# Sixteen mixing-gate blocks multiplied between the steps of two attentions

## The chip, the cores and the metric

The kernel runs on all 8 cores of one Trainium2 chip, the same program on each. The time is device microseconds of the slowest core, and the figure compared is the median over several executions. Each core has TensorE (PE, matrix products into PSUM), VectorE (DVE), ScalarE (ACT), GpSimd (POOL) and a queue engine (SP), which run their own instruction lists in order and wait for each other on semaphores.

## What is computed

One decoder layer: a modulated RMS norm, one wide projection, two attentions over the same input, and a merge. Cut to what matters here:

```python
h = _rms(x) * (1 + scale) + shift
q_a, k_a, v_a, gate_a, q_b, k_b, v_b, f_b, gate_b, m_a, m_b = split(h @ w_in)
o_a = diff_attn(q_a, k_a, v_a)            # 4 heads, two score maps each
o_b = forgetting_attn(q_b, k_b, v_b, F)   # 8 heads, F = cumsum(log_sigmoid(f_b + b_f))
y_a = (rms(o_a) * g * silu(gate_a)) @ w_out_a
y_b = (o_b * silu(gate_b)) @ w_out_b
y = (sigmoid(m_a) * y_a + sigmoid(m_b) * y_b) @ w_o      # m_a, m_b: 1024 columns each
out = x + gate_res * y
```

## The kernel before

Each core owns 256 of the 2048 prompt rows and 4 sampled rows (260 rows, `ROWS`), and computes keys and values of all 2048 positions for itself. A float32 operand is split into a high part that float32r holds and a low rest, and a product is made of three matmuls (high by high, high by low, low by high; `split_product`). The stages follow one another with a barrier between them:

1. `own_rows`: projection of the core's own rows. After the queries come 24 gate blocks of 128 columns (6 chunks of `GATES` with 4 blocks each; `NBLK` = 24): 8 of `gate_a` and `gate_b`, which get a silu, and 16 of `m_a` and `m_b`, which get a sigmoid. A block is 24 matmuls, 128x128 by 260 columns, into `own_g`. The weights of the chunks are loaded by SP, copied to the high part by ACT (L547) and to the low part by DVE (L552). GpSimd's queue stores each block to the scratch tensor `gates` (L538).
2. `keys_and_values` for A, then `attention_a`, then `keys_and_values` for B, then `attention_b`.
3. `sample` (attention of the 4 sampled rows over cached pages, which GpSimd gathers during attention B), and `merge`, which loads the 16 mixing blocks back as `mixes` (L2004) and multiplies.

The attentions are written out as steps. In attention A `STEPS` is 32: 24 score pieces (6 a head), and behind them with a delay of 8 steps 24 groups of "turn" (four transposes of probabilities) and "values" (their product with v). In attention B `STEPS` is 54: 6 steps a head, 3 of them with a score piece, and the turn and values groups 6 steps later. Of the 6 groups of a head the first four (wide) hold two key tiles for both query tiles, the last two (single) four key tiles for one query tile. In step n TensorE does the scores of the next piece, turn n+1, and values n; DVE computes the score's bias and minimum, then the low part of the probabilities (`low`); ACT the exponentials and the high part (`high`). The barrier of a values group is `p_low` from DVE.

The values products take both parts of the probabilities in one matmul (`both`, 2x256 or 2x128 columns), accumulate in `acc` with two slots by head parity, and DVE adds the two halves of a slot with a `reduce_sum` (`take` in A, `summed` in B).

In attention B the forget row of a head (`f_row`, 1 MB, broadcast to 128 partitions) is in one buffer. It is used by DVE for one score piece and by GpSimd, which adds the mask for the other two (L1608, two instructions a head). SP loads the next row when both are done with it. GpSimd issues three gathers of cache pages behind each mask pair (L1597).

Of the kernel before, what the change touches and what calls it, by code (L numbers as in the profile page):

```python
# [16 lines left out]
P = 128  # L17
F32 = mybir.dt.float32
# [139 lines left out]
def persistent(k, ctx):  # L158
# [10 lines left out]
    k.f_rows = dram("f_rows", [HB, SEQ])  # L169
# [131 lines left out]
class Heads:  # L301
# [5 lines left out]
    def __init__(self, k, ctx, tag, sampled, room=None):  # L307
        sb, ps, sem = tools(k, ctx, tag)
        self.k, self.sampled = k, sampled
# [77 lines left out]
    def turn(self, pe, n):  # L387
# [7 lines left out]
        else:  # L395
            for u in range(U):
                last = tr(self.turned_ps[:, u, :], self.normed[:, u, :, :].rearrange("p c d -> p (c d)"), self.k.ident[:])
# [44 lines left out]
def own_rows(k, ctx):  # L442
# [16 lines left out]
    CHUNKS = [C_QA, C_QB] + GATES  # L459
# [9 lines left out]
    S = sems(sem, "w_high w_low pair_done block_done sig_done gate_done stored q_stored "  # L469
# [3 lines left out]
    STORES_AT = (7 * KD, 7 * KD + 1)  # L473
    raw_in = [sem(f"raw_in{i}") for i in range(RAW)]
    out_in = [sem(f"out_in{i}") for i in range(OUTS)]
    NBLK = 4 * len(GATES)
# [8 lines left out]
    with nc.Block() as block:  # L485
        @block.sync
        def _(sp):
# [26 lines left out]
            for x in range(FIRST, NCH * KD):  # L514
                if x in STORES_AT:
                    store_queries(STORES_AT.index(x))
                load_w(x)
            sp.wait_ge(S["q_stored"], 128)
# [223 lines left out]

def key_buffers(k, ctx):
# [33 lines left out]
def keys_and_values(k, r):  # L777
# [7 lines left out]
    with ExitStack() as ctx:  # L785
# [7 lines left out]
        H = Heads(k, ctx, f"kvk{r}", (0,), room)  # L793
        H.out_stored = [lasting(k, f"keys{r}{b}") for b in range(2)]
# [512 lines left out]
def score_piece(k, pe_mm, out, q, u, piece):  # L1307
    qt, k0, n = piece
    rows = slice(qt * P, (qt + 1) * P)
    for c in range(0, n, 512):  # L1310
        cols = slice(k0 + c, k0 + c + 512)
        pe_mm(out[:, c:c + 512], q[:, u % HA, u // HA, HI, rows], k.keys[:, u, cols], start=True, stop=False, skip_group_check=True)
        last = pe_mm(out[:, c:c + 512], q[:, u % HA, u // HA, LO, rows], k.keys[:, u, cols], start=False, stop=True, skip_group_check=True)
# [17 lines left out]

def attention_a(k):
# [3 lines left out]
    with ExitStack() as ctx:  # L1336
# [6 lines left out]
        s_ps, t_ps, acc = ps("s", [P, 2, 1024]), ps("t", [P, 2, 512]), ps("acc", [P, 2, 2, OWN])  # L1343
# [12 lines left out]
        with nc.Block() as block:  # L1356
            @block.sync
            def _(sp):
                load_v(sp, 0)
                for n in range(2, HA):  # L1360
                    load_queries(k, sp, 0, n)
                load_v(sp, 1)
                for kt in range(RAW):
                    load_weights(k, sp, 1, kt)
                sp.wait_ge(S["top_done"], JOBS * HA)
                for j in range(2):
                    load_x(k, sp, 1, j)

            @block.gpsimd
            def _(pool):  # L1370
                clear_retired(k)

            @block.scalar
            def _(act):
# [24 lines left out]
                for n in range(STEPS):  # L1399
                    if n >= DELAY:  # L1400
                        high(*divmod(n - DELAY, NG_))
                    if 1 <= n <= JOBS * HA:
                        exponentials((n - 1) // JOBS, *order[(n - 1) % JOBS])
# [871 lines left out]
```

## Time and profile before

| what | value |
|---|---|
| median of 3 runs | 962.11 us (961.98 to 971.26) |
| the profiled execution | 957.73 us, span of its slowest core (core 3) 955.9 us |
| spans of the 8 cores | 933.3 to 955.9 us |
| PE, DVE, ACT, POOL busy | 800.0, 558.8, 344.0, 219.9 us |
| the 16 mixing blocks in `own_rows` | 134 to 185 us of the span |
| attention A | 423.7 to 508.5 us |
| attention B | 740 to 848.8 us |
| merge | 889 to 955.9 us |

The profiled execution took 957.73 us, 4.4 us less than the median of the runs. Stage limits are starts and ends of instructions in the trace of core 3, in us from the start of its span. Matmuls overlap in the records, so what a matmul costs is the distance between starts, and the busy time of PE is more than that.

### The profile page before, as it was taken

To read this page: it belongs to the slowest core of one execution; us is meant where nothing else is said; L and a number is where in the kernel's file an instruction comes from. 1 tells how busy PE (TensorE), PEld (TensorE's weight loads), DVE (VectorE), ACT (ScalarE), POOL (GpSimd) and SP (SyncE) were. 2 spreads that over 40 slices of the span, in tenths; PEclk is the share of its full clock that TensorE was granted. 3 is DMA by queue.
4 is the path that set the end of the run, shared out by engine and by line. 5 is a ranking of instruction groups with operands and counts; after the bars stand their busy time and mean duration, and the time that the engine had idled before them with its cause. 6 is when DMAs were issued, how large, how long until landed. Compare 5 with 4: busy or idle time off the path is not lost. (4 is left out here: it accounts for less than half of the span.)

```text
span 955.9 us, 11799 instructions; the slowest of 8 cores (933.3 to 955.9 us)
## 1 busy us (share of the span) xinstructions
PE 800.0 (84%) x4493; PEld 649.1 (68%) x4493; DVE 558.8 (58%) x891; ACT 344.0 (36%) x565; POOL 219.9 (23%) x176
## 2 busy tenths in 40 slices
PE   1688699759999999977777999999994787768698
PEld 0156699736877778855665799999994566553598
DVE  0277544145746666648877476666654577765574
ACT  1155344243423333226545232222222455633031
POOL 0022111124222223210003322222221656400200
PEclk9688799969999999988978999999997799978699
DMA  8893398183555564249343033333324876631641
GB/s 228 245 289 95 82 223 220 40 265 107 164 173 162 160 178 151 93 143 281 89 132 89 23 97 97 94 95 94 94 78 132 240 216 216 210 123 66 212 145 46
DMA packets 108489, 140.64 MB, mean 147 GB/s; under 512 B 7148, under 2 KB 82428, under 8 KB 106256
## 3 DMA queue, kind: packets, MB, share of 16 engines
q1 hardware_dynamic: 84624, 121.76, 42.9%
q10 hardware_dynamic: 21248, 10.71, 4.1%
q0 software_dynamic: 2560, 7.41, 2.3%
q8 instruction: 36, 0.59, 0.3%
q14 instruction: 21, 0.17, 0.1%
HBM read 112.42 MB, written 27.44 MB: 146 GB/s over the span
## 5 line engine op out<-in xcount | busy, mean ns | idle before, releaser
L203 PE MATMUL kv_v<-kv_w_hi,key_h_room 128*128 128x512 f32 (+2 forms) x768 | 183.4, 325 | 1.1 <-DVE kv_v_full L1092 1.1
L203 PE MATMUL kv_k<-kv_w_hi,key_h_room 128*128 128x512 f32 x512 | 173.1, 405 | 1.4 <-DVE key_h_room L1069 1.4
L203 PEld LDWEIGHTS kv_v<-kv_w_hi,key_h_room 128*128 128x128 f32 x768 | 129.3, 189 | 12.7 <-issue 1.2
L203 PE MATMUL kv_v<-kv_w_lo,key_h_room 128*128 128x512 f32 (+2 forms) x384 | 123.4, 321 | 0.0
L203 PEld LDWEIGHTS kv_k<-kv_w_hi,key_h_room 128*128 128x128 f32 x512 | 98.1, 192 | 29.6 <-issue 4.5
L366 POOL TENSOR_TENSOR kvk_rstd<-kvk_rstd,keep_neg_half 128x8 f32<-128x8 f32 (+1 forms) x34 | 57.7, 1696 | 250.6 <-DVE kvk_rstd L361 250.6
L203 PE MATMUL kv_k<-kv_w_lo,key_h_room 128*128 128x512 f32 x256 | 102.6, 401 | 0.0
L1069 DVE TENSOR_TENSOR key_h_room<-key_x_room,key_h_room 128x1024 fp32r<-128x1024 f32 x32 | 42.9, 1339 | 61.9 <-ACT key_h_room L985 61.9
L203 PEld LDWEIGHTS kv_v<-kv_w_lo,key_h_room 128*128 128x128 f32 x384 | 72.8, 189 | 5.6
L991 ACT ACTIVATE kv_v_row<-kv_v_full 128x512 fp32r<-128x512 f32 x32 | 20.2, 631 | 154.3 <-DVE kv_v_full L1092 113.5
L203 PE MATMUL own_g<-own_h_hi,own_w_hi 128*128 128x260 f32 x192 | 57.8, 301 | 10.1 <-DVE own_w_lo L552 6.0
L552 DVE TENSOR_TENSOR own_w_lo<-own_raw,own_w_hi 128x512 fp32r<-128x512 f32 x64 | 44.4, 739 | 23.6 <-ACT own_w_hi L547 23.0
L203 PE MATMUL own_g<-own_h_lo,own_w_hi 128*128 128x260 f32 x192 | 57.1, 297 | 0.0
L1065 DVE TENSOR_TENSOR key_x_room<-key_x_room,keep_modT 128x1024 f32<-128x1024 f32 x32 | 40.1, 1255 | 28.4 <-DMA key_x_room<-in_xT_keys 28.0
L203 PE MATMUL own_g<-own_h_hi,own_w_lo 128*128 128x260 f32 x192 | 56.7, 295 | 0.0
L350 ACT ACTIVATE weights_raw<-weights_raw 128x512 f32<-128x512 f32 x32 | 20.2, 633 | 101.2 <-DVE weights_raw L345 101.2
L203 PEld LDWEIGHTS kv_k<-kv_w_lo,key_h_room 128*128 128x128 f32 x256 | 49.3, 193 | 10.4
L408 POOL TENSOR_TENSOR weights_raw<-weights_raw,keep_gain_rows 16x512 f32<-16x512 f32 (+1 forms) x34 | 45.4, 1335 | 46.8 <-DVE weights_raw L379 45.2
L1734 PE MATMUL attb_acc<-attb_p_parts,attb_v 128*128 128x256 f32 (+1 forms) x128 | 36.6, 389 | 22.1 <-DVE attb_p_parts L1679 22.0
L203 PEld LDWEIGHTS own_g<-own_h_hi,own_w_hi 128*128 128x128 f32 x192 | 38.9, 203 | 11.1 <-DVE own_w_lo L552 6.7
L1102 DVE SCALAR_TENSOR_TENSOR key_keys<-kvk_heads_turned,keep_gains,key_keys 64x1024 fp32r<-64x1024 f32 x32 | 41.3, 1291 | 8.4 <-ACT key_keys L995 5.4
L379 DVE TENSOR_TENSOR weights_raw<-weights_raw,kvk_rstd 128x1024 f32<-128x1024 f32 x32 | 39.2, 1225 | 10.2 <-POOL kvk_rstd L366 10.0
(303 smaller groups left out, 1657.8 us busy)
## 6 DMA issues: line engine op xcount, KB each, us to landing
own_raw<-in_w_in SPq DMA_DIRECT2D x64, 256.0 KB, 7.6
key_x_room<-in_xT_keys SPq DMA_DIRECT2D x32, 512.0 KB, 5.5
scratch_values<-kv_v_row SPq DMA_DIRECT2D x32, 512.0 KB, 3.3
own_raw<-in_w_ada SPq DMA_DIRECT2D x8, 1024.0 KB, 10.9
key_x_room<-in_x_keys SPq DMA_DIRECT2D x16, 512.0 KB, 5.6
key_x_room<-scratch_f_rows SPq DMA_DIRECT2D x8, 1024.0 KB, 7.7
attb_v<-scratch_values ACTq DMA_DIRECT2D x6, 1024.0 KB
weights_raw<-in_w_in SPq DMA_DIRECT2D x8, 516.0 KB, 6.1
```

The source lines that it names most:

```text
L203: ins = k.nc.tensor.matmul(out, left(lp, kt), right(rp, kt), start=first and n == 0, stop=last and n == len(terms) - 1, skip_group_check=True)
L350: self.k.nc.scalar.activation(self.sq[:], self.z[:], ACT.Square).then_inc(self.S["squared"], 1)
L366: self.k.nc.gpsimd.tensor_tensor(self.rstd[0:pn, :], self.rstd[0:pn, :], self.k.neg_half[0:pn, 0:U], ALU.pow).then_inc(self.S["rstd_done"], 1)
L379: ins = self.k.nc.vector.tensor_tensor(self.normed[:], z.unsqueeze(2).to_broadcast([P, U, 2, DH]), r.unsqueeze(3).to_broadcast([P, U, 2, D ...
L408: self.k.nc.gpsimd.tensor_tensor(self.out[0:rows, n % 2, :, :], rows_in, gain, ALU.mult).then_inc(self.S["gained"], 1)
L552: nc.vector.tensor_tensor(w[c % 2][LO][:, kt, :], raw[:, x % RAW, :], w[c % 2][HI][:, kt, :].bitcast(F32), ALU.subtract).then_inc(S["w_low ...
L991: a.activation(v_part[HI], v_like(j), ACT.Copy).then_inc(S["v_high"], 1)
L1065: v.tensor_tensor(tile, tile, k.modT[:, KD:2 * KD, 0:1].to_broadcast([P, KD, P]), ALU.mult).then_inc(S["modulated"], 1)
L1069: v.tensor_tensor(h[j % 2][LO][:], x[:, j % XR, :, :], h[j % 2][HI][:].bitcast(F32), ALU.subtract).then_inc(S["h_low"], 1)
L1102: v.scalar_tensor_tensor(dst, H.turned_ps[DH:P], k.gains[DH:P, G_K[r]:G_K[r] + 1], dst.bitcast(F32), ALU.mult, ALU.subtract).then_inc(H.S[ ...
L1734: last = mm(acc[:, h % 2, :, rows], v_parts[h % 2][:, kt, :], p_parts[:, n % 2, :, cols], start=kt == 0, stop=kt == TILES - 1, skip_group_ ...
```

## The change

The projection keeps only the first 8 gate blocks, and stores the projected input `h_own` in both parts (2 MB) to a scratch tensor `h_kept`. The stores of the queries move behind the weight loads. A class `Mixes` makes the 16 mixing blocks in the attentions, 6 in A and 10 in B: SP loads a block's weights (512 KB, in pieces of 512 bytes) into one buffer, ACT copies the high part, GpSimd subtracts for the low part, TensorE multiplies a third or a quarter of the block in each of 3 or 4 steps, ACT copies the raw sum out of PSUM, and GpSimd's queue stores it. `h_kept` is loaded back over the keys of heads whose scores are done. To free a bank of PSUM, `acc` has one slot: the values products go part by part, 256 or 128 columns wide, and the next head's first values group waits until the sum was taken. In B ACT now reads `acc` directly. The merge applies the sigmoid to the loaded blocks, half of them at a time, and ACT waits for the load first. Keys are placed in another order (`key_place`), so that finished heads lie together.

```diff
-    CHUNKS = [C_QA, C_QB] + GATES
+    CHUNKS = [C_QA, C_QB] + GATES[:2]
...
+            sp.wait_ge(R.S["low_done"], 3)
+            for part in (HI, LO):
+                sp.dma_start(k.h_kept[:, part * KD:(part + 1) * KD, :], h_own[part][:].bitcast(F32)).then_inc(S["h_stored"], 16)
+            for b in range(2):
+                store_queries(b)
...
+class Mixes:
+    def load(self, sp, i):
+        if i:
+            sp.wait_ge(self.S["mix_low"], i)
+        c = C_M + (self.first + i) * P
+        sp.dma_start(self.raw, self.k.t["w_in"].rearrange("(a p) c -> p a c", p=P)[:, :, c:c + P]).then_inc(self.S["mix_raw_in"], 16)
+    def high(self, act, i):
+        act.wait_ge(self.S["mix_raw_in"], 16 * (i + 1))
+        if i >= 2:
+            act.wait_ge(self.S["mix_block"], i - 1)
+        self.k.nc.scalar.activation(self.parts[i % 2][HI], self.raw, ACT.Copy).then_inc(self.S["mix_high"], 1)
+    def low(self, pool, i):
+        pool.wait_ge(self.S["mix_high"], i + 1)
+        self.k.nc.gpsimd.tensor_tensor(self.parts[i % 2][LO], self.raw, self.parts[i % 2][HI].bitcast(F32), ALU.subtract).then_inc(self.S["mix_low"], 1)
+    def product(self, pe, n):
...
+            if n == self.start[i]:
+                pe.wait_ge(self.S["mix_rows_in"], 32)
+                pe.wait_ge(self.S["mix_low"], i + 1)
...
@@ attention_a @@
+        M = Mixes(k, sem, 0, 14, [3] * MIXES_A, shaped(k.w_raw[:, 0, 0:D], (KD, P)), last_row, outs, ps("mix", [P, 512])[:, 0:ROWS])
-                        mm(out, v_hi[:, kt, :], both, start=kt == 0, stop=False, skip_group_check=True)
-                        if rows.start == 0:
-                            last = mm(out[:, HI, :], v_lo[:, kt, :], both[:, HI, :], start=False, stop=False, skip_group_check=True)
-                        else:
-                            last = mm(out, v_lo[:, kt, :], both, start=False, stop=kt == TILES - 1, skip_group_check=True)
+                        mm(out, v_hi[:, kt, :], p_hi, start=kt == 0, stop=False, skip_group_check=True)
+                        mm(out, v_hi[:, kt, :], p_lo, start=False, stop=False, skip_group_check=True)
+                        last = mm(out, v_lo[:, kt, :], p_hi, start=False, stop=kt == TILES - 1, skip_group_check=True)
...
@@ attention_b, and its program on SP @@
+        M = Mixes(k, sem, MIXES_A, 18, [4, 4, 3, 4, 3, 4, 3, 4, 3, 4], shaped(k.row_room, (KD, P)), last_row[:], outs, ps("mix", [P, 512])[:, 0:ROWS])
                 for h in range(2, HB):
                     load_f(h)
+                    for i in range(1, M.n):
+                        if (M.start[i - 1] - 1) // NG_ + 1 == h:
+                            M.load(sp, i)
...
@@ attention_b, GpSimd @@
+                for n in range(STEPS):
+                    h, g = divmod(n, NG_)
+                    if g == 2 and h + 1 < HB:
+                        mask_rows(h + 1)
+                    if g == 3:
+                        for cache, page in gathers[PER_HEAD * h:PER_HEAD * (h + 1)]:
+                            gather(cache, page)
+                    if n + 2 in M.start:
+                        M.low(pool, M.start.index(n + 2))
+                    if n in M.end:
+                        M.store(pool, M.end.index(n))
...
@@ attention_b, ScalarE, ahead of the step's exponentials and of shifted @@
+                    if n + 2 in M.start:
+                        i = M.start.index(n + 2)
...
+                        M.high(act, i)
...
@@ merge, ScalarE @@
+                act.wait_ge(S["mixes_in"], 16)
+                for half in range(2):
+                    for kt in range(4 * half, 4 * half + 4):
+                        u_high(kt)
+                    part = mixes[:, NBK * half:NBK * (half + 1), :]
+                    a.activation(part, part, ACT.Sigmoid).then_inc(S["mixed"], 1)
```

Block i of attention B starts at step 18, 22, 26, 29, 33, 36, 40, 43, 47 and 50; its `high` and `low` stand two steps earlier.

The order of instructions shows what stands in line at two places. The first is GpSimd in attention B, from the mask of head 1 on. Before:

```order
L1608 TENSOR_TENSOR attb_masked<-key_x_room,attb_mask 128x1024 x2
L1597 DMA cache_pages<-in_cache_a_k,attb_index 128x512 x2
L1597 DMA cache_pages<-in_cache_b_k,attb_index 128x512
L1608 TENSOR_TENSOR attb_masked<-key_x_room,attb_mask 128x1024 x2
L1597 DMA cache_pages<-in_cache_b_k,attb_index 128x512 x3
```

And now, the same place (L1724 is the mask, L1712 a gather, L1379 the low part of a mixing block's weights, L1406 the store of a block):

```order
L1724 TENSOR_TENSOR attb_masked<-key_x_room,attb_mask 128x1024 x2
L1712 DMA cache_pages<-in_cache_a_k,attb_index 128x512 x2
L1712 DMA cache_pages<-in_cache_b_k,attb_index 128x512
L1379 TENSOR_TENSOR key_keys<-key_x_room,key_keys 128x1024
L1724 TENSOR_TENSOR attb_masked<-key_x_room,attb_mask 128x1024 x2
L1379 TENSOR_TENSOR key_keys<-key_x_room,key_keys 128x1024
L1712 DMA cache_pages<-in_cache_b_k,attb_index 128x512 x3
L1406 DMA scratch_gates<-attb_outs 128x260
L1379 TENSOR_TENSOR key_keys<-key_x_room,key_keys 128x1024
```

The weights' low part of a block now stands behind the mask of the next head and, in the first block, behind three gathers.

The second is TensorE in attention B at step 18, the first with a mixing block (`attb_s` are scores, `attb_t` a turn, `attb_acc` values). Before:

```order
L1312 MATMUL attb_s<-key_keys,key_h_room 128x512
L1313 MATMUL attb_s<-key_keys,key_h_room 128x512
L1312 MATMUL attb_s<-key_keys,key_h_room 128x512
L1313 MATMUL attb_s<-key_keys,key_h_room 128x512
L1321 MATMUL attb_t<-keep_ident,attb_e 128x128 x4
L1734 MATMUL attb_acc<-attb_p_parts,attb_v 128x512 x2
L1312 MATMUL attb_s<-key_keys,key_h_room 128x512
```

And now, with the two single groups of the head before ahead of it:

```order
L1330 MATMUL attb_t<-keep_ident,attb_e 128x128 x4
L1863 MATMUL attb_acc<-attb_p_parts,attb_v 128x128 x8
L1321 MATMUL attb_s<-key_keys,key_h_room 128x512
L1322 MATMUL attb_s<-key_keys,key_h_room 128x512
L1321 MATMUL attb_s<-key_keys,key_h_room 128x512
L1322 MATMUL attb_s<-key_keys,key_h_room 128x512
L1330 MATMUL attb_t<-keep_ident,attb_e 128x128 x4
L203 MATMUL attb_mix<-key_keys 128x260 x6
L1863 MATMUL attb_acc<-attb_p_parts,attb_v 128x256 x4
```

Six matmuls of a block stand between the turn and the values of the step, and the values are more and narrower matmuls.

## Rows read from the trace of the kernel before

**Rows 1.** Busy time by stretch (window: its length, then each engine's busy time and count).

```profile
core 3: us, PE busy (x) PEld busy (x) DVE busy (x) ACT busy (x) POOL busy (x), PEclk, DMA share, GB/s
134.50:185.60 51.10, 47.81 (x380) 47.20 (x378) 15.84 (x25) 18.55 (x40) 8.63 (x16) 0.97 0.63 158
...
462.00:508.50 46.50, 37.24 (x202) 30.79 (x201) 33.21 (x57) 22.11 (x39) 0.00 (x0) 0.88 0.40 114
...
764.30:848.80 84.50, 64.12 (x351) 49.11 (x349) 60.09 (x101) 48.04 (x86) 39.05 (x26) 0.98 0.57 182
```

**Rows 2.** ScalarE's timeline, projection stage (start, length, instruction, idle before).

```profile
133.97 0.39 ACT L601 ACTIVATE own_sig<-own_g 128x260 f32<-128x260 f32 x1 [1.47 <-PE own_g L203]
...
164.94 0.39 ACT L604 ACTIVATE own_out<-own_g 128x260 f32<-128x260 f32 x1 [1.47 <-PE own_g L203]
...
185.24 0.39 ACT L604 ACTIVATE own_out<-own_g 128x260 f32<-128x260 f32 x1 [2.51 <-PE own_g L203]
```

**Rows 3.** TensorE's timeline, attention A.

```profile
448.53 0.40 PE L1312 MATMUL atta_s<-key_keys,key_h_room 128*128 128x512 f32 x1
...
450.61 0.40 PE L1312 MATMUL atta_s<-key_keys,key_h_room 128*128 128x512 f32 x1
...
457.28 0.66 PE L1321 MATMUL atta_t<-keep_ident,atta_e 128*128 128x128 f32 x4 [1.18 <-DVE atta_e L1443]
460.22 0.58 PE L1498 MATMUL atta_acc<-atta_p_parts,atta_v_hi 128*128 128x256 f32 x1 [2.29 <-DVE atta_p_parts L1448]
```

**Rows 4.** TensorE's timeline, end of attention A.

```profile
502.21 0.60 PE L1321 MATMUL atta_t<-keep_ident,atta_e 128*128 128x128 f32 x4
...
503.82 0.60 PE L1321 MATMUL atta_t<-keep_ident,atta_e 128*128 128x128 f32 x4
```

**Rows 5.** TensorE's timeline, attention B.

```profile
785.73 0.39 PE L1312 MATMUL attb_s<-key_keys,key_h_room 128*128 128x512 f32 x1
...
786.65 0.60 PE L1321 MATMUL attb_t<-keep_ident,attb_e 128*128 128x128 f32 x4
...
788.66 0.74 PE L1734 MATMUL attb_acc<-attb_p_parts,attb_v 128*128 128x256 f32 x4
789.24 0.60 PE L1321 MATMUL attb_t<-keep_ident,attb_e 128*128 128x128 f32 x4
```

**Rows 6.** GpSimd's timeline, attention B.

```profile
764.31 4.25 POOL L1608 TENSOR_TENSOR attb_masked<-key_x_room,attb_mask 128x1024 f32<-128x1024 f32 x2 [4.13 <-DMA key_x_room<-scratch_f_rows]
...
778.32 4.23 POOL L1608 TENSOR_TENSOR attb_masked<-key_x_room,attb_mask 128x1024 f32<-128x1024 f32 x2 [6.21 <-DMA key_x_room<-scratch_f_rows]
782.69 0.97 POOL L1597 DMA_INDIRECT cache_pages<-in_cache_b_k,attb_index  x1
783.93 0.94 POOL L1597 DMA_INDIRECT cache_pages<-in_cache_b_k,attb_index  x1 [0.27 <-issue]
...
791.21 4.25 POOL L1608 TENSOR_TENSOR attb_masked<-key_x_room,attb_mask 128x1024 f32<-128x1024 f32 x2 [5.12 <-DMA key_x_room<-scratch_f_rows]
```

**Rows 7.** Groups of instructions by line and shape (busy us, mean ns, idle before).

```profile
L955 POOL TENSOR_TENSOR kv_w_lo<-weights_raw,kv_w_hi 128x1024 fp32r<-128x1024 f32 x3 | 7.4, 2459 | 22.1 <-ACT kv_w_hi L972 22.1
```

**Rows 8.** DMA issues on the page (KB each, median us to landing).

```profile
key_x_room<-in_xT_keys SPq DMA_DIRECT2D x32, 512.0 KB, 5.5
...
key_x_room<-scratch_f_rows SPq DMA_DIRECT2D x8, 1024.0 KB, 7.7
```

**Rows 9.** Waits in attention B (engine, line, releaser: total us, times, longest).

```profile
PE attb_acc L1734 <- DVE attb_p_parts L1679: 22.0, 29, 2.9
...
DVE attb_e L1670 <- DMA key_x_room<-scratch_f_rows: 14.0, 6, 5.8
```

**Rows 10.** Timeline of the merge's start.

```profile
895.06 6.74 PE L2138 MATMUL mrg_banks<-key_x_room 128*128 128x128 f32 x24 [5.40 <-DVE key_x_room L2063]
...
898.74 0.76 ACT L2032 ACTIVATE key_h_room<-keep_oT 128x260 fp32r<-128x260 f32 x2 [9.82 <-DVE keep_oT L2080]
```

**Rows 11.** DMA issues in the merge's first 17 us.

```profile
mrg_mixes<-scratch_gates SPq DMA_DIRECT2D x1, 2080.0 KB, 15.0
```

More of the change, by code:

```diff
@@ L1371, in _ @@
                 clear_retired(k)
+                M.low(pool, 0)
+                M.low(pool, 1)
+                for i in range(M.n):
+                    M.store(pool, i)
+                    if i + 2 < M.n:
+                        M.low(pool, i + 2)
+                M.await_stores(pool)
             @block.scalar
@@ L1452, in take @@
                     dve.wait_ge(S["pv_done"], NG_ * (h + 1))
-                    v.reduce_sum(k.oT[:, h, 0:OWN], acc[:, h % 2, :, :].rearrange("p s q -> p q s"), AX.X).then_inc(S["taken"], 1)
+                    v.tensor_copy(k.oT[:, h, 0:OWN], acc).then_inc(S["taken"], 1)
                 dve.wait_ge(k.dist_in, 16)
                 for n in range(STEPS):
+                    if n >= DELAY + NG_ and (n - DELAY) % NG_ == 0:
+                        take((n - DELAY) // NG_ - 1)
                     if n < JOBS * HA:
@@ L1588, in _ @@
                     load_queries(k, sp, 1, n)
+                sp.wait_ge(S["mask_made"], 1)
+                M.load(sp, 0)
+                sp.wait_ge(S["s_done"], 2 * JOBS)
+                M.load_rows(sp)
                 for h in range(2, HB):
                     load_f(h)
+                    for i in range(1, M.n):
+                        if (M.start[i - 1] - 1) // NG_ + 1 == h:
+                            M.load(sp, i)
+                for i in range(1, M.n):
+                    if (M.start[i - 1] - 1) // NG_ + 1 >= HB:
+                        M.load(sp, i)
             @block.gpsimd
@@ L1602, in _, with mask_rows @@
                 pool.wait_ge(S["mask_made"], 1)
-                for h in range(HB):
+                def mask_rows(h):
                     pool.wait_ge(f_in, 16 * (h + 1))
@@ L1643, in _ @@
                         high(*divmod(n - DELAY, NG_))
+                    if n in M.end:
+                        M.copy(act, M.end.index(n))
+                    if n + 2 in M.start:
+                        i = M.start.index(n + 2)
+                        if i < 2:
+                            act.wait_ge(S["s_done"], (3 + i) * JOBS)
+                        M.high(act, i)
                     h, g = divmod(n, NG_)
@@ L1729, in values @@
                         pe.wait_ge(v_in[h % 2], 16 * (h // 2 + 1))
-                        if h >= 2:
-                            pe.wait_ge(S["summed"], h - 1)
+                        if h:
+                            pe.wait_ge(S["placed"], h)
                     pe.wait_ge(S["p_low"], n + 1)
                     for kt, cols, rows in group_products(g):
-                        last = mm(acc[:, h % 2, :, rows], v_parts[h % 2][:, kt, :], p_parts[:, n % 2, :, cols], start=kt == 0, stop=kt == TILES - 1,
-                                  skip_group_check=True)
+                        for part in (HI, LO):
+                            last = mm(acc[:, rows], v_parts[h % 2][:, kt, :], p_parts[:, n % 2, part, cols], start=kt == 0 and part == HI,
+                                      stop=kt == TILES - 1 and part == LO, skip_group_check=True)
                     last.then_inc(S["pv_done"], 1)
```

134 lines of the change are left out of this document (90 added, 44 removed).

## The prediction

> **What bounds the kernel now.** I read the busy time by stretch first, since an average over stages says nothing of a change that takes work out of one and puts it into two others. In 134.5 to 185.6 us TensorE is busy for 47.8 of 51.1 us at clock 0.97 [rows 1]: the sixteen blocks leave no room. ScalarE's timeline gives their pace: its copies at 164.94 and 185.24 are seven blocks apart, so 2.90 us a block [rows 2], or 0.121 us for each of its 24 matmuls. In attention A from 462 on TensorE is busy 37.2 of 46.5 us, in attention B from 764.3 on 64.1 of 84.5 us [rows 1]; records overlap, so the free time is more than the rest. The question is what sets the pace of these two stages and whether the new work fits the holes.
>
> In A a wide step repeats in 2.08 us (448.53 to 450.61, the same first score matmul, no wait in the rows) [rows 3]: TensorE itself is the bound there. Holes come once a head, where the turn waits 1.18 us for DVE's difference and the next values 2.29 us [rows 3]. At the end, without scores, a step takes 1.61 us [rows 4]. In B the bound is another. The mask pairs of GpSimd start at 764.31, 778.32 and 791.21, the last two 12.9 us apart, each after a wait for the forget row [rows 6]: 4.23 us of mask, then SP may load the next row, which lands some 8.6 us later (791.21 less 778.32 less 4.23; median 7.7 [rows 8]). DVE waits for the row 14.0 us in 6 heads, and TensorE for DVE's low part 22.0 us [rows 9]. A head of 12.9 us is one turn of this loop.
>
> **What is taken away.** The seventh and eighth gate block are as before. ScalarE's last operation on them is at 133.97, on the last mixing block at 185.24 [rows 2]: 51.3 us. The stage then ends with a store's landing, as before. The stores of queries and `h_own` (6 MB) run beside the gate blocks, and I cost them at nothing; with that cover gone they would cost 2 MB at the 158 GB/s of [rows 1], 13 us. I take **-51 us**.
>
> **Narrow values products.** Single groups had 256 columns in one matmul, and now have 128. Four of 256 columns take 0.58 us (788.66 to 789.24 [rows 5]), which is what a wide group now is; with two of 512 it was about the same. No row has a float32r product of 128 columns. From below: half of 0.12, 0.06 us. From above: the merge's L2138 makes its 12 float32 products as 24 records in 6.74 us at the half clock [rows 10], 0.28 us a record-pair at the full one. I take 0.20, nearer the only other 128-column product that isn't a transpose. A single group in A (12 instead of 8 matmuls, 2.4 us for 0.97) costs 1.4 us more, one in B (8 for 4, 1.6 for 0.58) 1.0.
>
> The row shows only ends of a range. The Trainium skill (TensorE: Matmul & The Clock Gate, "Back-to-back issue gap") puts a warm matmul of 128 columns at about 56 ns, which speaks for the lower end; by it attention A would end 8 us sooner than I reckon and B, where TensorE mostly waits, some 3, and the sum would be about 11 us less. No row here shows it for float32r.
>
> **Attention A.** TensorE gets 6 x 2.90 = 17.4 us in steps 14 to 31, 0.97 a step. Eight wide steps are already full: +7.7. Four wide steps at the end of 1.61 us have work of 0.4 turn, 0.7 values, 0.97 mix = 2.1 and less latency: +0.5 each, +2. The six single steps have a hole (1.18 + 2.29) in every second: half of 6 x 0.97, +3. The eight single groups, half hidden in those holes: +5.6. `acc` has one slot: DVE must do `take` ahead of its next score, and waits for the values group; in the rows DVE goes on at once. About 1 us in each of 3 heads: +3. Sum **+21 us**, from +11 (narrow at 0.06, holes filled) to +28.
> ScalarE's `high` waits for a load. Its loop is 1.05 high, 2.46 GpSimd [rows 7], 0.5 issue, 5.5 landing (the row of `xT_keys` has the same size and the same pieces [rows 8]), 9.6 us a block with semaphores. Three steps of 3.05 us are 9.2, so it costs little here.
>
> **Attention B.** If only TensorE counted: a score step has 0.92 scores (785.73 to 786.65 [rows 5]), 0.4 turn, 0.72 mix, 0.5 values = 2.5, one without scores 1.6, with a single group 2.7; a head 3 x 2.5 + 1.6 + 2 x 2.7 = 14.5 us in place of 12.9. But GpSimd is in line. Its order in a head is mask, three gathers (1.24 us each, 782.69 to 783.93 [rows 6]), and `low` of each block in between, 2.46 us. TensorE waits for `low` in the middle of a step, with its values behind it, and behind these DVE's `place` and next scores. I follow the times from the arrival of head 2's row = 0:
> - Row 3 arrives at 12.9, mask to 17.1, gathers to 20.9, `low` of block 0 to 23.4. TensorE is at step 18 at about 12. It waits **11 us**.
> - SP has block 1's load ahead of row 4, and it waits for this `low`. So row 4 comes at 33, mask to 37.2, `low` to 39.8. TensorE is at step 22 at 31.6: **8 us**.
> - Block 2 (52) has no wait of its own, but ScalarE waits for its load with `shifted` behind: 2 us. Block 3 stands behind mask 5, whose second half needs step 27's score, and three gathers: 64.9 for 58.7, **6 us**.
> - Block 4 at 75.6 by its load. Block 5 behind row 6 (79.5), mask and gathers: 90.5 for 83.5, **7 us**. Block 6: row 7 is behind block 6's load and comes at 100; 106.8 for 98.7, **8 us**.
> - Blocks 7 to 9 go at the pace of load, high and low: 117, 128, 138. The last steps end at 147.
> Before, this stretch was 764.3 to 848.8, 84.5 us. That is +62.5. Before it, SP has 2 MB of rows and 0.5 MB of weights ahead of row 2: 2.5 MB at the 182 GB/s of [rows 1] are 14 us if nothing overlaps and none if the engines have room for it: +5. Sum **+67 us**, from +40 (the waits half as long) to +80 (the load ahead at 14 us, and landings some us later).
>
> **Merge.** ScalarE now waits for the mixes before its first copy. They land 15.0 us after issue at 889.8 [rows 11], 904.8; the copy was at 898.74 [rows 10], and TensorE was busy with the spreads to 901.7. +3 to +6, **+4 us**. The two sigmoids (2080 columns, about 2 us each) lie beside TensorE's products.
>
> **Sum.** 957.7 - 51 + 21 + 67 + 4 = 998.8 for the profiled execution. The median of the runs lies 4.4 us above it, and I put the same on: **1003 us**.
>
> **Rivals.**
> *GpSimd keeps up.* The gathers and masks turn out to be out of the way of `low` (the row arrives earlier, because the steps are longer than 12.9 us a head). Then B grows by TensorE's 14.5 for 12.9 in six heads, 10 us, and 5 for the load ahead, and 5 for `acc`: 957.7 - 51 + 21 + 20 + 4, plus 4.4 = 956. For it: steps get longer, the loop doesn't. Against it: the loop's mask is what `low` stands behind, by program.
> *The holes take it all* (the other side). One mechanism: TensorE's 22.0 us of waits in B and the holes in A are filled by the blocks, and narrow products cost 0.06. A +11, B 29 - 22 = +7, no wait for `low`: 957.7 - 51 + 11 + 7 + 4 + 4.4 = 933. It decides by whether `low` is done when TensorE comes to step 18; the order puts it 11 us late.
> *Worse transport.* Each 512 KB load lands in 10 us in place of 5.5 (the loads of values and rows of 1 MB are beside it; B's engines were 0.57 busy at 182 GB/s [rows 1]). The five blocks that go by the loads cost 4.5 us more each in B, and A 6: 1003 + 22 + 6 = 1031 at most.
> *The change doesn't bring what it says.* The stage still ends late on the stores at 13 us: 1016.
>
> **How the numbers follow.** My forecast 0.62 (975 to 1018); GpSimd keeps up 0.15 (948 to 974); holes take it all 0.08 (925 to 948); worse transport 0.12 and late stores 0.03. The range 960 to 1020 takes in most of the first two. A measurement of this kernel can tell about 1% from no change, 9.6 us: faster than 952.5 is the holes' case and part of the second, 0.11; within 952.5 to 971.7 the rest of it and the forecast's edge, 0.14; slower 0.75.
>
> **What would show it.** In the profile after: no `own_g` beyond 135 us, and the next stage 51 us sooner. `attb_mix` waiting for GpSimd's `low` (L1379) in blocks 0, 1, 3, 5, 6, over 30 us in all; the longest first. Attention B of about 180 us, A of about 106. Row loads of the forget rows issued right after a `low`. The products of 128 columns 0.2 us apart. The first high copy of the merge at the landing of the mixes. It would be wrong if `attb_mix` waits for nothing, or if the narrow products are cheap and the masks never stand ahead of a needed `low`.

## The result and the profile after

The changed kernel takes 986.83 us (median of 4 runs, 985.92 to 988.02), the kernel before 962.82 on the same chip (4 runs). The ratio is 1.0245, with a 95% interval of 1.0209 to 1.0280: slower. The profiled execution took 988.02 us, the one before 957.73. Some executions of each kernel show the cores of one die at a lower granted clock and take some per cent longer; the times and ratios in this document leave them out.

The stages, in the profiled execution, from the first to the last product of each (in the merge, of its banks); medians of the 8 cores, us:

| | before | changed | difference |
|---|---|---|---|
| start of attention A | 420.4 | 370.3 | -50.1 |
| attention A | 84.7 | 103.2 | +18.5 |
| end of A to start of B | 231.6 | 233.4 | +1.8 |
| attention B | 106.0 | 162.1 | +56.1 |
| end of B to first merge product | 41.4 | 43.2 | +1.8 |
| merge | 58.9 | 63.1 | +4.2 |

How far such stage times can be trusted shows in kernels that share a stage: with the same code of A (the changed kernel and the experiments e2 to e6, e9, e10 and e12 below) it took 100.4 to 103.2 us, with the same code of B and no block (e1, e7, e8, e11) 101.2 to 102.7. A difference of 2 or 3 us between two such profiles says little by itself.

The next rows are all of the slowest core of the changed kernel, core 2, where B took 169.3 us. First the end of the projection on ScalarE's timeline, which answers to [rows 2]: the last operation on a gate block is at 132.22, for 185.24 before.

```profile
132.22 0.39 ACT L604 ACTIVATE own_sig<-own_g 128x260 f32<-128x260 f32 x1 [2.51 <-PE own_g L203]
```

Busy time by stretch, for [rows 1]: A from the first mixing block, then the whole of B. TensorE has 54.1 of 58 us in A. In B it has 126.4 of 169.3 at a granted clock of 0.82; the same view of the kernel before, over the whole of B, stands behind it with 81.5 of 106.6 at 0.92.

```profile
414.00:472.00 58.00, 54.12 (x386) 51.12 (x384) 34.64 (x58) 29.67 (x50) 15.63 (x10) 0.91 0.63 175
...
705.70:875.00 169.30, 126.40 (x783) 113.95 (x784) 68.35 (x113) 71.74 (x124) 81.85 (x55) 0.82 0.61 176
```

```profile
740.20:846.80 106.60, 81.54 (x415) 62.23 (x416) 71.29 (x120) 59.19 (x104) 53.36 (x36) 0.92 0.64 198
```

The waits in B, for [rows 9]. ScalarE's 31.7 us for raw weights is the new row to see: `high` stands in line with the exponentials and the copies of probabilities, and VectorE's wait for ScalarE is 70.0 us, for 16.6 before (the last row, from the kernel before). TensorE's idle time ahead of a mixing block is 7.5 us put down to GpSimd's `low` and 4.7 put down to "issue", which is `low` too, as its timeline shows below for the longer of the two: 12.2 us in all.

```profile
DVE attb_p_parts L1815 <- ACT attb_p_parts L1758: 70.0, 31, 9.5
ACT attb_p_parts L1758 <- PE attb_t L1330: 53.0, 25, 11.9
POOL attb_masked L1724 <- DMA key_x_room<-scratch_f_rows: 44.4, 6, 12.6
ACT key_keys L1375 <- DMA key_x_room<-in_w_in: 31.7, 9, 9.8
...
PE attb_mix L203 <- POOL key_keys L1379: 7.5, 2, 4.4
...
PE attb_mix L203 <- issue: 4.7, 2, 3.6
```

```profile
DVE attb_p_parts L1679 <- ACT attb_p_parts L1630: 16.6, 21, 1.6
```

GpSimd's timeline, for [rows 6], and below it SP's, show the arrival of row 2 (the mask at 738.51) and blocks 0 and 1. `low` of block 0 (755.15) stands behind a mask and three gathers, and behind a row that came late: row 2 was asked for behind the 2 MB of `h_kept` (722.03) and arrived at 738.5, 20.6 us after row 1.

```profile
738.51 4.22 POOL L1724 TENSOR_TENSOR attb_masked<-key_x_room,attb_mask 128x1024 f32<-128x1024 f32 x2 [12.58 <-DMA key_x_room<-scratch_f_rows]
...
747.31 4.23 POOL L1724 TENSOR_TENSOR attb_masked<-key_x_room,attb_mask 128x1024 f32<-128x1024 f32 x2 [0.96 <-DMA key_x_room<-scratch_f_rows]
751.68 0.96 POOL L1712 DMA_INDIRECT cache_pages<-in_cache_a_k,attb_index  x1
752.95 0.95 POOL L1712 DMA_INDIRECT cache_pages<-in_cache_a_k,attb_index  x1 [0.30 <-issue]
754.20 0.95 POOL L1712 DMA_INDIRECT cache_pages<-in_cache_b_k,attb_index  x1 [0.30 <-issue]
755.15 2.36 POOL L1379 TENSOR_TENSOR key_keys<-key_x_room,key_keys 128x1024 fp32r<-128x1024 f32 x1
768.49 4.22 POOL L1724 TENSOR_TENSOR attb_masked<-key_x_room,attb_mask 128x1024 f32<-128x1024 f32 x2 [10.98 <-DMA key_x_room<-scratch_f_rows]
772.68 2.34 POOL L1379 TENSOR_TENSOR key_keys<-key_x_room,key_keys 128x1024 fp32r<-128x1024 f32 x1
```

```profile
722.03 0.32 SPq L1362 DMA_DIRECT2D key_keys<-scratch_h_kept  x1
...
757.54 0.38 SPq L1369 DMA_DIRECT2D key_x_room<-in_w_in  x1
758.01 0.97 SPq L1645 DMA_DIRECT2D key_x_room<-scratch_f_rows  x1
775.04 0.38 SPq L1369 DMA_DIRECT2D key_x_room<-in_w_in  x1
```

SP asks for the next weights only when `low` is done (757.54), and for the next forget row behind them. ScalarE's timeline shows what that makes of the next two blocks: the weights asked for at 757.54 and 775.04 end its waits at 766.06 and 783.61, 8.5 and 8.6 us later.

```profile
766.06 1.06 ACT L1375 ACTIVATE key_keys<-key_x_room 128x1024 fp32r<-128x1024 f32 x1 [3.40 <-DMA key_x_room<-in_w_in]
...
783.61 1.06 ACT L1375 ACTIVATE key_keys<-key_x_room 128x1024 fp32r<-128x1024 f32 x1 [3.82 <-DMA key_x_room<-in_w_in]
```

TensorE's timeline, for [rows 5]: eight values products of 128 columns from 729.55 to 730.49, 0.118 us each, the weight loads of another such group, and the start of block 6, whose wait of 3.62 us ends when `low` does (838.33 and 2.33 us, 840.66).

```profile
729.55 1.11 PE L1863 MATMUL attb_acc<-attb_p_parts,attb_v 128*128 128x128 f32 x8
730.49 0.45 PE L1321 MATMUL attb_s<-key_keys,key_h_room 128*128 128x512 f32 x1
...
749.50 0.97 PEld L1863 LDWEIGHTS attb_acc<-attb_p_parts,attb_v 128*128 128x128 f32 x8 [0.74 <-DVE attb_p_parts L1815]
...
840.77 0.99 PE L203 MATMUL attb_mix<-key_keys 128*128 128x260 f32 x3 [3.62 <-issue]
```

The merge's start, for [rows 10 and 11]: ScalarE's first copy waits 13.84 us for the mixes, and the chain of waits that ended last goes through that load.

```profile
932.13 0.73 ACT L2162 ACTIVATE key_h_room<-keep_oT 128x260 fp32r<-128x260 f32 x2 [13.84 <-DMA mrg_mixes<-scratch_gates]
```

```profile
918.91 13.20 DMA mrg_mixes<-scratch_gates
932.13 0.43 ACT key_h_room L2162
```

### The profile page after: what moved, and what is told of

It is laid out like the page before. It is cut to its first block and busy times, and to the rows that moved or that the text cites. A ratio compares the mean times of both kernels' runs of the same rounds, so it can differ in the third digit from the quotient of the medians.

```text
span 986.2 us, 12142 instructions; the slowest of 8 cores (967.4 to 986.2 us)
## 1 busy us (share of the span) xinstructions
PE 814.5 (83%) x4685; PEld 674.4 (68%) x4685; DVE 540.2 (55%) x851; ACT 346.5 (35%) x552; POOL 260.4 (26%) x192
## 5 line engine op out<-in xcount | busy, mean ns | idle before, releaser
L1815 DVE TENSOR_TENSOR attb_p_parts<-attb_t,attb_p_parts 128x512 fp32r<-128x512 f32 x48 | 33.1, 689 | 70.8 <-ACT attb_p_parts L1758 70.0
L1863 PE MATMUL attb_acc<-attb_p_parts,attb_v 128*128 128x256 f32 (+1 forms) x256 | 43.5, 309 | 26.4 <-DVE attb_p_parts L1815 14.8
L1863 PEld LDWEIGHTS attb_acc<-attb_p_parts,attb_v 128*128 128x128 f32 x256 | 38.2, 217 | 29.6 <-DVE attb_p_parts L1815 15.2
L203 PE MATMUL attb_mix<-key_keys 128*128 128x260 f32 x230 | 42.1, 321 | 12.2 <-POOL key_keys L1379 7.5
L1724 POOL TENSOR_TENSOR attb_masked<-key_x_room,attb_mask 128x1024 f32<-128x1024 f32 x16 | 33.9, 2134 | 53.7 <-DMA key_x_room<-scratch_f_rows 44.4
L1758 ACT ACTIVATE attb_p_parts<-attb_t 128x512 fp32r<-128x512 f32 x48 | 28.4, 593 | 53.4 <-PE attb_t L1330 53.0
```

The lines of the kernel that those rows point to most:

```text
L203: ins = k.nc.tensor.matmul(out, left(lp, kt), right(rp, kt), start=first and n == 0, stop=last and n == len(terms) - 1, skip_group_check=True)
L1724: nc.gpsimd.tensor_tensor(masked[:, qt, :], f_row[:, qt * PIECE:(qt + 1) * PIECE], mask[:], ALU.add).then_inc(S["masked"], 1)
L1758: a.activation(p_parts[:, n % 2, HI, :], t_ps[:, n % 2, :], ACT.Copy).then_inc(S["p_high"], 1)
L1815: v.tensor_tensor(p_parts[:, n % 2, LO, :], t_ps[:, n % 2, :], p_parts[:, n % 2, HI, :].bitcast(F32), ALU.subtract).then_inc(S["p_low"], 1)
L1863: last = mm(acc[:, rows], v_parts[h % 2][:, kt, :], p_parts[:, n % 2, part, cols], start=kt == 0 and part == HI, stop=kt == TILES - 1 and ...
```

## The experiments

In the diffs and tables the runs have the numbers of their order: e1 the new sums, and so on to e12.

Four theories of B's growth stood at first: the single place for raw weights, GpSimd's order, TensorE's added products, and the new sums. The stage times below are medians of the 8 cores in the profiled execution of each kernel, so that one stage can be read apart from the others.

**The new sums alone** (on the kernel before).

```diff
-        acc = ps("acc", [P, 2, 2, OWN])
+        acc = ps("acc", [P, 512])[:, 0:OWN]          # in A and B; products part by part
-    mm(acc[:, h % 2, :, rows], v[...], p_parts[:, n % 2, :, cols], ...)
+    for part in (HI, LO): mm(acc[:, rows], v[...], p_parts[:, n % 2, part, cols], ...)
```

> The kernel before, with only the accumulators changed: one slot of 256 columns in place of two slots of two parts, so part-wise products of 256 and 128 columns, the take ahead of the scores in A, the sum of the parts left to the products in B. No gate block is moved. If the accumulators hold the attentions (TensorE waits for the take, VectorE for the moved half), this alone costs 4 us a head group in A and B, some 8 to 12 us in all: 971 to 975 us. If the loss lies in how the weights reach the products, as I think after reading the trace, it costs under 5 us: 962 to 967 us.

Two executions took 952.8 and 958.9 us, against a median of 962.5 before; too few for an interval, and shorter than either case had it. A took 88.8 us (84.7 before), B 101.2 (106.0). So the sums cost 4 us in A and gave 5 in B, where VectorE no longer adds the parts (8 instructions of 0.68 us and a step between ScalarE and them). In A TensorE's busy time is 4.2 us longer (medians of the 8 cores) and its idle time 0.7 us shorter: here the cost is the 64 more products.

**A second place for raw weights; `low` first on GpSimd; fewer products.** Three kernels, each the changed one with one edit in B:

```diff
+        raw_two = sb("raw_two", [P, KD, P])         # e2: raws[i % 2], loads a block earlier
-        outs = sb("outs", [P, 2, ROWS])
+        outs = sb("outs", [P, 1, ROWS])
```

```diff
+                    if n + 2 in M.start: M.low(pool, ...)      # e3: was behind both
                     if g == 2 and h + 1 < HB: mask_rows(h + 1)
-                    if g == 3: three gathers
+                    if g in (3, 4, 5): one gather
```

```diff
-                                 range(at, min(at + per, KD)), ...
+                                 [at], ...                     # e4: 108 of 240 products left in B
```

> The changed kernel, with a second place for the raw weights in attention B, so that the load of a block is queued one block earlier (paid for in room with one place for the copied sums in place of two). Theory 1, the single raw place holds B (ScalarE stands 31.7 us for landings): 20 to 30 us faster than the changed kernel, 957 to 967 us, and ScalarE's waits for the raw weights under 8 us. Theory 2, GpSimd's order holds it (the low part stands behind a mask and three gathers): 0 to 8 us faster, 979 to 987. Theory 3, TensorE's extra products hold it: within 3 us of 987.

> The changed kernel, with GpSimd's low part of a block ahead of the mask and the gathers of the same step, and one gather a step in place of three in a row. Theory 1 (the single raw place): 0 to 6 us faster, 981 to 987, since ScalarE still waits for the landing. Theory 2 (GpSimd's order): 12 to 20 us faster, 967 to 975, the wait of TensorE for the low part at blocks 0, 1, 3, 5 and 6 gone. Theory 3: within 3 us of 987.

> The changed kernel, with only one of the eight slices of each block's product made at each of its steps in attention B (9 to 12 of 24 products a block; these ten gate blocks come out incomplete, so the output isn't the reference's); loads, parts, copies and stores stay. Theory 3 (TensorE's own extra work holds B): some 13 products of about 0.13 us a block left out, 10 blocks: 15 to 17 us faster, 970 to 972. Theories 1 and 2 (the transport of the weights): within 5 us of 987, 982 to 987.

| | time, us | ratio to before | B, us (162.1 changed) |
|---|---|---|---|
| e2, second place | 980.82 | 1.0188 (1.0128 to 1.0247) | 156.9 |
| e3, `low` first | 975.84 | 1.0125 (1.0035 to 1.0214) | 150.7 |
| e4, fewer products | 986.47 | 1.0249 (1.0172 to 1.0326) | 160.0 |

Leaving out 132 products moved nothing that can be told from noise. Part of that is the clock: from step 18 on, where the blocks stand, the granted clock fell from 0.88 to 0.79, and TensorE's busy time by 5.8 us only (medians of the 8 cores), where 132 products at 0.122 are 16. Its idle time there stayed at 25 to 27 us, so the waits remain when the work goes. Both transport edits help in B (the interval of e2 overlaps that of the changed kernel, that of e3 only just), the order on GpSimd twice as much as the second place, and neither as much as its theory asked. In e2 the row of ScalarE's wait for raw weights is gone; in its place TensorE still waits for `low`, and ScalarE for the store that frees the one place for sums:

```profile
PE attb_mix L203 <- POOL key_keys L1381: 11.1, 2, 8.2
...
ACT attb_outs L1404 <- DMA scratch_gates<-attb_outs: 6.5, 3, 4.4
```

In e3 it is the other way: TensorE's wait for `low` is down to 1.2 us, and ScalarE still waits for weights.

```profile
ACT key_keys L1375 <- DMA key_x_room<-in_w_in: 20.7, 8, 6.3
...
PE attb_mix L203 <- POOL key_keys L1379: 1.2, 1, 1.2
```

**Both together, and no loads at all.** e5 is e2 with e3. In e6 the changed kernel loads raw weights in B once, and makes the other nine blocks from the first one's.

> The changed kernel, with both edits to the transport in attention B: the second place for the raw weights and the low part ahead of mask and gathers. Alone they took about 6 us (162 to 157 us for B) and 10 us (to 150) off. If transport holds B, they add up or better: B at 141 to 146 us, 966 to 971 us. If TensorE's busy time holds it (117 us at a granted clock of 0.89 with 20 us of start that no block can fill), B can't fall under 137, the stage stays over the 107 of before by 30, and the gain of the own stage is just paid back: 962 at best, not under the kernel before. If the two edits cured the same waits, 975 to 978.

> The changed kernel, with the loads of raw weights in attention B left out but for the first (nine blocks are then made from the first block's weights, so the output isn't the reference's); every part, product, copy and store stays. If the landings (ScalarE's 31.7 us and the forget rows' slower transport) hold B: B at 135 to 142 us, 960 to 967 us. If GpSimd's order does: 975 to 982, as waits of TensorE for the low part stay. If TensorE does: within 3 us of 987.

e5: 971.71 us, ratio 1.0106 (1.0054 to 1.0159), B 148.7. e6: 971.61, 1.0124 (1.0057 to 1.0191), B 144.7. Taking every load away gives B 17.4 us, the two edits 13.4: less than 5.2 and 11.4 together, since they free partly the same time. Both miss their best cases by some us and lie between the cases expected. Even without loads B stays 43 us over the 101.2 that it takes with the new sums and no block.

**Both, with few products** (3 of a block's 24).

```diff
+            if self.first and at + per < KD: continue
-                                 range(at, min(at + per, KD)), ...
+                                 [KD - 1], ...
```

> The kernel of both transport edits, with 3 of the 24 products of each of B's ten blocks left (the ten gate blocks come out incomplete, so the output isn't the reference's); loads, parts, copies and stores stay. If TensorE's own time is what is left of B's growth: 210 products at 0.13 us are 27 us of its 110, B falls from 148 to 120 to 128, 943 to 952 us. If transport is still what holds it: B within 5 us of 148, 967 to 972.

971.89 us, 1.0121 (1.0056 to 1.0186); B 142.1. With 210 products fewer B is only 6.6 us shorter than in e5. That refutes my view that TensorE's time was all that was left in e5. As in e4 the clock took part of the gain: from step 18 on it fell from 0.93 to 0.85, and the busy time from 90.4 to 76.2 us, 14 us for 210 products. The waits name another hold behind it: the single place for sums, which I had made to gain room.

```profile
ACT attb_outs L1406 <- DMA scratch_gates<-attb_outs: 21.9, 5, 6.8
...
PE attb_acc L1869 <- ACT attb_outs L1406: 17.8, 4, 6.4
```

**Kept rows later, the merge's wait moved** (on e5), **and two places for sums again** (on that).

```diff
-                M.load_rows(sp)                      # e10: ahead of load_f(2)
                 for h in range(2, HB):
                     load_f(h)
+                    if h == 2: M.load_rows(sp)
...
-                act.wait_ge(S["mixes_in"], 16)       # e10, merge
                 for half in range(2):
                     for kt in range(4 * half, 4 * half + 4): u_high(kt)
+                    if half == 0: act.wait_ge(S["mixes_in"], 16)
```

```diff
-        outs, o_moved = sb("outs", [P, 1, ROWS]), sb("o_moved", [P, 2, OWN])
+        outs, o_moved = sb("outs", [P, 2, ROWS]), sb("o_moved", [P, OWN])      # e12
```

> The kernel of both transport edits, with the 2 MB of kept rows loaded behind forget row 2, and in the merge ScalarE's wait for the mixes behind its first four key copies. Row 2 came 20.6 us after row 1, and VectorE stood 9 us for it. If the order of the two loads is what it costs: B 6 to 9 us shorter, 139 to 142. The merge: 2 to 3 us shorter, if the 13 us landing of the mixes held the copies; nothing if the gates' landing ahead of it holds them. In all 960 to 965. If the kept rows just come late for block 0 (needed by step 18), B stays at 146 to 150 and it is 968 to 971.

> The kernel of the run before last (second raw place, low part first, kept rows behind row 2, the merge's wait moved), with the two places for copied sums that the changed kernel has; the room comes from the moved halves of the heads, of which even and odd ones use different partitions. In the runs with one place ScalarE stood 16 to 22 us for the store of a block before it could copy the next, and TensorE 12 to 18 us for ScalarE. If this is the last of the transport's waits and not hidden by others: B falls from 144 by 8 to 12 us to 132 to 136, where TensorE's busy time (110 us and 20 of start) nearly fills it, 954 to 958 us in all. If other waits end last there anyway (ScalarE's and VectorE's own order), B stays within 4 us of 144: 962 to 965. In neither case is B within 20 us of the 106 of the kernel before.

e10: 964.29 us, 1.0053 (1.0025 to 1.0081). B 144.0, 4.7 less than e5, a little under what was expected, and VectorE's wait for rows falls from 19.6 to 9.0 us. The merge takes 59.1 us, for 63.1 in the changed kernel, 65.1 in e5 and 58.9 before: the wait for the mixes was the whole of its growth. e12: 963.68, 1.0059 (1.0031 to 1.0086); B 140.4, so two places gave only 3.6 us. The 16 to 22 us of waits for the store were mostly hidden by others. Of the whole row of repairs this is the end: B is 39 us over 101.2, and the kernel still isn't faster than before. Not every wait is gone, as TensorE still stands 3.4 us for `low` and 6.5 more ahead of a block's products:

```profile
PE attb_mix L203 <- issue: 6.5, 3, 4.1
```

The busy time of B on one core each, the sums alone (e1) and then e12, shows what is left. The first row of each is steps 0 to 17, which have no block, the second the rest:

```profile
742.30:773.50 31.20, 25.09 (x120) 20.05 (x121) 18.22 (x32) 15.09 (x26) 21.42 (x15) 0.76 0.74 227
773.50:843.50 70.00, 61.37 (x426) 52.15 (x424) 48.57 (x82) 43.23 (x79) 31.73 (x21) 1.00 0.62 200
```

```profile
707.50:742.40 34.90, 24.51 (x121) 19.71 (x122) 18.85 (x32) 15.05 (x26) 18.12 (x12) 0.85 0.93 269
742.40:844.80 102.40, 91.14 (x665) 85.14 (x664) 56.11 (x82) 56.58 (x99) 64.23 (x44) 0.93 0.66 199
```

Over the whole of B TensorE is busy 86.46 and 115.65 us, 29.2 us longer for 240 products (0.122 each, at a clock of 0.93 and 0.91), as much as they cost in the projection. Behind step 18 its idle time is 8.6 us without blocks and 11.3 with them, so the holes weren't filled, and even filled they could have hidden only some 9 us of the 29. By the medians of the 8 cores, of the 39 us 7 lie in steps 0 to 17 (29.2 us in e1, 36.2 in e12), where no block is multiplied but rows and weights are loaded, and 32 behind them, where busy time grows by 30 us and idle time by 3. That the products are most of what is left in e12 is argued from these rows: no run left them out with two places for sums.

**What beats both kernels.** e8 is the kernel before with the new sums in B alone. e7 makes four blocks in A, twelve in the projection, and uses the new sums in A and B. e11 is e7 with A's sums in one slot of two parts (wide products, `reduce_sum`) and the merge's wait moved as in e10.

```diff
-    CHUNKS = [C_QA, C_QB] + GATES[:2]
+    CHUNKS = [C_QA, C_QB] + GATES[:2] + GATES[3:]       # e7, e11
-MIXES_A = 6
+MIXES_A = 4                                          # and none in B
```

> The kernel before, with attention B's accumulators alone as in the changed kernel: one slot, products by part, the halves added straight from the accumulator. In the run with both accumulators B took 101 us against 106 and A 89 against 85. If these are two separate effects: 5 to 6 us under the kernel before, 956 to 958. If B's 5 us came only from what A's change did to the granted clock, within 2 us of it.

> Four blocks multiplied in attention A, twelve left in the own stage; attention B with its new sums (one slot, part-wise products) and no block; the merge as in the changed kernel. Own stage 4 x 3.2 = 13 us shorter; A 4 us longer by its accumulators and 4/6 of 14 us = 10 us by the blocks; B 5 us shorter; merge 2 to 4 us longer: 958 to 963, no change. If a block costs A nothing (holes take it), 948 to 952.

> The kernel with four blocks in A, with A's sums in one slot of two parts (wide products as in the kernel before, and the sum of the parts on VectorE), and the merge's wait moved as in the run above. If A's 4 us come from the 48 more and narrower products: A 3 to 4 us shorter than 95, 949 to 951 us. If they come from the single slot, whose take TensorE awaits: A stays at 95 or 1 us more (the sum of two parts takes 0.68 us, the copy 0.42), 952 to 955. The merge as above: 0 to 3 us less.

| | time, us | ratio to before | A | B | merge |
|---|---|---|---|---|---|
| e8 | 954.11 | 0.9944 (0.9910 to 0.9979) | 84.8 | 102.7 | 60.7 |
| e7 | 952.71 | 0.9932 (0.9896 to 0.9967) | 94.7 | 101.3 | 62.9 |
| e11 | 948.68 | 0.9874 (0.9833 to 0.9916) | 94.2 | 102.5 | 59.5 |

e8 shows that B's sums are worth 3.3 us in B and about half a per cent by themselves. In e7 A is 10 us longer for four blocks (6 us without what the sums cost it), which saved 13 in the projection; the 3 us that this leaves go back to the merge, which takes 4, and e7 isn't told apart from e8. No change was expected of e7 (958 to 963); the 5 us of B's sums and a gap 2.7 us shorter between B and the merge are what it gained. e11 gets the merge's share back (ScalarE waits 1.26 us for the mixes, at its sigmoid and not at its first copy), and is 1.3% faster than the kernel before. Its interval and that of e8 just touch (0.9916 and 0.9910), so what the four blocks add to B's sums is hardly told from nothing. Its A is 0.5 us shorter than e7's, no difference by the spread above: wide products over one slot give nothing back. The busy time of A (e7, then e11, a core near the median each) tells more than the length:

```profile
404.00:498.60 94.60, 79.15 (x480) 68.06 (x480) 65.65 (x111) 47.85 (x81) 12.92 (x8) 0.89 0.65 190
```

```profile
401.10:495.50 94.40, 76.34 (x415) 63.15 (x416) 66.51 (x111) 48.17 (x81) 13.40 (x8) 0.89 0.66 190
```

With wide products TensorE is busy 2.8 us less and idle 2.6 us more. So the 4 us of A are busy time with the narrow products (e1), and become idle time without them. The single slot is the likely wait, but no row of TensorE's waits names it, and it is not shown. The merge's wait in e11, at the sigmoid:

```profile
898.01 1.94 ACT L2145 ACTIVATE mrg_mixes<-mrg_mixes 128x2080 f32<-128x2080 f32 x1 [1.26 <-DMA mrg_mixes<-scratch_gates]
```

## Why the prediction was right, and where not

**The sign and the range held:** 1003 was forecast, 986.8 measured, and the rivals that end below 975 did not come. The mechanism put behind B, which carries the sum, did not hold in its size, and that B came out near is in part luck. The 4.4 us between the profiled execution and the median did not come either: here the profiled one lies 1.2 us above. Step by step, on the slowest core:

- *Own stage, -51.* It is 51.3 there, 50.1 by the medians. The stores cost nothing; late stores fell as a rival.
- *Attention A, +21.* Measured +18.5, of which 4 are the sums (e1). The forecast had 8.6 for the sums, and 12.7 for the blocks, which took 14.5. The term for narrow products was mis-sized: 0.118 us each and not 0.20 makes a single group 0.45 us longer and not 1.4, 3.6 us over the eight groups, and by e1 hardly any of it is hidden. The 3 us for the single slot have no row of their own. The lower bound of 0.06 was wrong in kind: it halves the price of 256 columns with the columns, and the rows show nearly the same price for both. The forecast named what the sum would be by the Trainium skill (TensorE: Matmul & The Clock Gate, "Back-to-back issue gap"), with 56 ns a product; that figure is for a matmul alone, and for a stream in which each matmul has a weight load, as here, the same section gives 81 ns. The row shows 118. By the Trainium skill (the same page, "LDWEIGHTS (loading the stationary operand)") a load of 128 columns takes an estimated 107 ns. Eight of them beside such products start 0.111 us apart, so the trace is near it, and the loads rather than the columns seem to pace these products.
- *Attention B, +67.* +62.7 on the slowest core (8.7 before row 2's arrival, 54.0 from then on, forecast as 5 and 62.5), but the median core has +56. The stretch was near, its parts were not. First, the weights land in 8.5 us and not 5.5, in the direction of the rival of worse transport (which had 10), so ScalarE stands 31.7 us for them and holds the probabilities behind it; without the loads B is 17.4 us shorter (e6). Second, `low` behind mask and gathers was forecast as the one mechanism with 40 us of TensorE's waits, in blocks 0, 1, 3, 5 and 6; they are 12.2 us, in blocks 0, 1, 3 and 6, and the edit that removes them gives 11.4 (e3). This is the step that missed most. Third, the kept rows ahead of row 2 cost 4.7 (e10), as forecast. Fourth, I reckoned that a head full of TensorE's own work takes 14.5 us for 12.9, 10 us in six heads, since the blocks would fill the holes in the 12.9; in e12, without most of the waits, B is still 34 us over the kernel before, TensorE is busy 29 us longer than in e1, and most of the holes are still there (13.4 us of idle time behind step 18, for 17.7 before; medians of the 8 cores). So 40 us of waits were forecast where 12 came, and what took their place was not forecast: the loads through ScalarE, and products that filled few holes. The sums gave back 5 us that I did not see, since in [rows 9] TensorE's 22.0 us of waits for VectorE (9.9 in e1) looked like holes for the new work and were partly the old sums' doing.
- *Merge, +4.* +4.2, by the wait for the mixes, shown by e10 and e11.
- *GpSimd keeps up* fell: with `low` first, B still takes 150.7. *The holes take it all* fell hardest: with the transport repaired as far as e12 does it, B is 34 us over the kernel before.

What it would show: no `own_g` beyond 135 us (the last at 132.22), a forget row asked for right after a `low` (758.01), A near 106 us (103.2) and the merge's first copy at the landing of the mixes came as written. The waits of `attb_mix` for `low` over 30 us did not (12.2, the longest in block 1 and not in block 0), nor did B of about 180 us (169.3 on the slowest core, 162.1 by the median), nor products of 128 columns 0.2 us apart (0.118).

## What to carry to other kernels

Before work is moved into the holes of another stage, take the engine's idle time in just the steps that are to have it: here 240 products of 0.122 us, 29 us, met some 9 us behind step 18 with the new sums. With every hole filled they would have saved 9 of the 29; in fact none was, and B grew by more than the products took in the projection. Count the transport of moved work on each queue that it joins: one place for raw data makes a chain (load, high, low, next load) that stands in line with all that ScalarE, GpSimd and SP do for the stage. And try the parts of a change apart: the sums, four blocks of sixteen and a moved wait were a gain of 1.3%, with nearly half of it from B's sums alone, and the whole was a loss of 2.5%.

## What the runs showed of the hardware

- In float32r the number of columns hardly matters up to 260: products of 128 columns start 0.111 us apart within their group (729.71 to 730.49), those of 256 columns 0.118 (788.89 to 789.24 in the kernel before), those of 260 in the projection 0.121 [rows 2]. The first of a group takes longer, so that a group of eight with 128 columns is 0.94 us and one of four with 256 is 0.58 [rows 5]. The score products of 512 columns start 0.23 apart.
- TensorE's granted clock over B (a mean between the levels 1.2 and 2.4 GHz, the latter being 1) was 0.92 before, 0.93 with the new sums, 0.82 in the changed kernel with its stalls, and 0.81 in e9, which has the fewest products and long waits. TensorE's busy time over that of e1 is 0.122 us for each of the 240 products at 0.91 (e12), and 0.166 at 0.82 (126.4 less 86.46), where the other products of the stage are slower too. So a stalled stage loses twice, and leaving products out of it gained little for that reason also: the clock fell with them (e4, e9).
- VectorE's minimum of two columns, 128x1, took 2.04 us where it met GpSimd's `low`, and ended with it (755.15 + 2.36 = 757.51); the longest of the eight before was 0.71. The low part of the probabilities stood behind it. The Trainium skill (SBUF — State Buffer, "Who interferes with whom") says that a VectorE instruction with two inputs in SBUF contends with a GpSimd instruction that reads SBUF, and that the port pair they share is an exclusive lock. The row agrees.

```profile
755.50 2.04 DVE L1810 TENSOR_TENSOR attb_top<-attb_top 128x1 f32<-128x1 f32 x1
757.46 0.68 DVE L1815 TENSOR_TENSOR attb_p_parts<-attb_t,attb_p_parts 128x512 fp32r<-128x512 f32 x1
```
